# Chunk steps of a Mamba-2 scan: end weights behind the C scaling, products by kind, output weights 2 and 3 fetched and split later

## The edit

SyncE fetches output weight units 2 and 3 at its step 4 instead of ahead of the steps, and units 4 and 5 behind the first two reloads of x instead of at step 6. GpSimd's `end_weight` waits for the C scaling of its chunk. ScalarE splits units 2 and 3 (high part) at steps 5 and 6 instead of 2 and 4, and VectorE (low part) both at step 8, ahead of its gating, instead of at steps 2 and 4. `chunk_y` issues the products by kind: `dsk` of 8 heads, `dec` of 8 heads, `dsk` of 4, `dec` of 4, then `cea` of all 12; it waits for the state only ahead of the second group.

```diff
@@ SyncE
             cea_load(2)
-            for k in (2, 3):
-                unit(U_OUT + k, wv["w_out"][:, :, k * P:(k + 1) * P])
             for q_ in range(2, CH):
...
-                if q_ == 6:
-                    for k in (4, 5):
+                if q_ == 4:
+                    for k in (2, 3):
                         unit(U_OUT + k, wv["w_out"][:, :, k * P:(k + 1) * P])
             for n in range(2):
                 eng.wait_ge(c_sum, (4, 7)[n])
                 eng.dma_start(x[:, 0:YT, cols(n)], x_spill[:, 0:YT, cols(n)]).then_inc(s_back[n], 16)
+            for k in (4, 5):
+                unit(U_OUT + k, wv["w_out"][:, :, k * P:(k + 1) * P])
@@ GpSimd, end_weight
+                wait(eng, c_ready, 2 * (q_ - 1))
                 eng.tensor_tensor(xde[q_ % 2][:, :, :], xdt[q_ % 2][:, :, :],
@@ ScalarE
-                if q_ in (2, 4):
-                    hi_unit(U_OUT, q_ // 2 + 1, 0)
+                if q_ in (5, 6):
+                    hi_unit(U_OUT, q_ - 3, 0)
@@ VectorE
                     scale_c(q_ + 1)
+                if q_ == CH:
+                    w_pair(U_OUT + 2)
                 gate_chunk(q_)
...
-                if q_ in (2, 4):
-                    w_split(U_OUT + q_ // 2 + 1)
@@ TensorE, chunk_y
-                wait(eng, h_upd, q_ - 1)
-                for j in range(YT):
-                    o = a[:, P * j:P * j + P] if j < 4 else b[:, P * (j - 4):P * (j - 4) + P]
-                    heads = [(2 * j + e, o[64 * e:64 * e + 64, :]) for e in range(2)]
-                    for e in range(2):
-                        half = slice(64 * e, 64 * e + 64)
-                        eng.matmul(o[half, :], dsk[half, j, :], xs[half, j, tok], start=True, stop=False)
-                    if j % 3 == 0:
-                        eng.wait_ge(wg_ready, 2 * q_ + j // 3 + 1)
-                    for h, oh in heads:
-                        mm = eng.matmul(oh, xdt[q_ % 2][:, h, :], dec[(q_ - 1) % 3][:, h, :], start=False, stop=q_ == 1)
-                    if q_ > 1:
-                        if j % 3 == 0:
-                            eng.wait_ge(c_ready, 2 * (q_ - 2) + j // 3 + 1)
-                        for h, oh in heads:
-                            mm = eng.matmul(oh, hT[:, HD * h:HD * h + HD], cea[q_ % 2][:, h, :], start=False, stop=True)
+                outs, ends = [], (6, 7, 10, 11)
+                for h0_, h1_ in ((0, 8), (8, HEADS)):
+                    if h0_:
+                        wait(eng, h_upd, q_ - 1)
+                    for h in range(h0_, h1_):
+                        j, half = h // 2, slice(64 * (h % 2), 64 * (h % 2) + 64)
+                        outs.append(a[half, P * j:P * j + P] if j < 4 else b[half, P * (j - 4):P * (j - 4) + P])
+                        eng.matmul(outs[h], dsk[half, j, :], xs[half, j, tok], start=j in (0, 4), stop=False)
+                    for h in range(h0_, h1_):
+                        if h % HG == 0:
+                            eng.wait_ge(wg_ready, 2 * q_ + h // HG + 1)
+                        mm = eng.matmul(outs[h], xdt[q_ % 2][:, h, :], dec[(q_ - 1) % 3][:, h, :], start=False,
+                                        stop=q_ == 1 and h in ends)
+                if q_ > 1:
+                    for h in range(HEADS):
+                        if h % HG == 0:
+                            eng.wait_ge(c_ready, 2 * (q_ - 2) + h // HG + 1)
+                        mm = eng.matmul(outs[h], hT[:, HD * h:HD * h + HD], cea[q_ % 2][:, h, :], start=False, stop=h in ends)
                 mm.then_inc(yd_ready, 1)
```

## The program it belongs to

```python
def ssd_chunked(x, dt, a, bm, cm, h0, chunk):
    acs = jnp.cumsum(dtc * a, axis=2)
    decay = jnp.exp(jnp.where(causal, acs[l] - acs[s], -jnp.inf))
    scores = jnp.einsum('bclgn,bcsgn->bclsg', cc, bc)
    wgt = scores[..., None] * decay * dtc[:, :, None]
    y_diag = jnp.einsum('bclsgk,bcsgkp->bclgkp', wgt, xc)
    decay_end = jnp.exp(acs[:, :, -1:] - acs) * dtc
    states = jnp.einsum('bclgn,bclgk,bclgkp->bcgkpn', bc, decay_end, xc)
    def step(h, inp):
        st, dec = inp
        return h * dec[..., None, None] + st, h
    h_last, h_prev = lax.scan(step, h0, ...)
    y_off = jnp.einsum('bclgn,bcgkpn,bclgk->bclgkp', cc, h_prev, jnp.exp(acs))
...
y = y + xs * d_skip          # then gate by silu(z), norm
out = concat([pool_out, y]) @ w_out
```

## Baseline

| what | value |
| --- | --- |
| time, median of 3 | 2360.21 us (2357.85 to 2360.32) |
| profiled execution | 2359.61 us, span 2357.8 us |
| granted TensorE clock, mean | 0.996 |
| PE busy | 2322.9 us, 99% of the span |
| DVE / ACT / POOL busy | 52% / 25% / 3% |
| chunk steps, first product of step 1 to last product of step 8 | 1109.75 to 1180.66 us |

### Profiler output for the unedited kernel

One profiled execution on the slowest core, in us unless ns is written; L12 is line 12 of the kernel. 1 busy time (PEld: TensorE's weight loads), 2 busy tenths in 40 slices (PEclk: granted clock), 3 DMA queues, 4 the chain that ended last, 5 costly groups with the idle time before them and its releaser, 6 DMA issues.

```text
span 2357.8 us, 37288 instructions
## 1 busy us (share of the span) xinstructions
PE 2322.9 (99%) x15084; PEld 2246.7 (95%) x15084; DVE 1219.8 (52%) x2337; ACT 593.7 (25%) x1020; POOL 59.0 (3%) x100
## 2 busy tenths in 40 slices
PE   7999999999999999999999999999999999999999
PEld 7999999999999999985799988999999999999998
DVE  6544444444445775465867435256444444444445
ACT  6111111111112332245523134141211211111112
POOL 0000000000000000022300000000000000000000
PEclk9999999999999999998999999999999999999999
DMA  4111111111111421067424334311111111111111
GB/s 148 45 46 36 53 36 53 53 48 41 36 53 37 126 61 40 28 174 239 158 81 128 125 108 152 105 51 37 54 40 49 53 53 36 39 50 44 45 36 75
DMA packets 185421, 169.23 MB, mean 72 GB/s; under 512 B 6659, under 2 KB 165137, under 8 KB 185065
## 3 DMA queue, kind: packets, MB, share of 16 engines
q1 hardware_dynamic: 185329, 167.94, 22.9%
HBM read 147.98 MB, written 20.04 MB: 71 GB/s over the span
## 4 chain that ended last, share of the span: by engine, by line
PE 61%; DVE 2%; ACT 1%; DMA 0%; issue 0%; SPq 0%; DVEq 0%; ACTq 0%
PE bank L2265 17%; PE bank L2266 17%; PE bank L2267 17%; PE bank L2860 1%; PE bank L2872 1%; PE bank L2756 1%; PE bank L2760 1%; PE bank L2964 1%; PE bank L2892 1%; PE bank L2765 0%; PE bank L2881 0%; DMA out_mem_k_prompt_dram<-kst 0%; PE bank L2914 0%; PE bank L2776 0%; PE bank L2697 0%
## 5 line engine op out<-in xcount | busy, mean ns | idle before, releaser
L2265 PE MATMUL bank<-h_hi,w_hi 128*128 128x352 f32 x3120 | 1011.2, 324 | 5.7 <-DVE h_lo L1351 2.8
L2266 PE MATMUL bank<-h_lo,w_hi 128*128 128x352 f32 x3120 | 1000.5, 321 | 0.0
L2267 PE MATMUL bank<-h_hi,w_lo 128*128 128x352 f32 x3120 | 1000.1, 321 | 0.0
L2265 PEld LDWEIGHTS bank<-h_hi,w_hi 128*128 128x128 f32 x3120 | 586.0, 188 | 7.8 <-DVE w_lo L1322 3.2
L2266 PEld LDWEIGHTS bank<-h_lo,w_hi 128*128 128x128 f32 x3120 | 587.2, 188 | 0.0
L2267 PEld LDWEIGHTS bank<-h_hi,w_lo 128*128 128x128 f32 x3120 | 585.6, 188 | 0.0
L1416 DVE SCALAR_TENSOR_TENSOR x<-bank,x 128x352 f32<-128x352 f32 x528 | 276.3, 524 | 187.6 <-PE bank L2267 187.3
L2265 PE MATMUL bank<-mid_hi,w_hi 128*128 128x352 f32 x1056 | 341.3, 323 | 1.2 <-DVE x L1416 1.2
L2266 PE MATMUL bank<-mid_lo,w_hi 128*128 128x352 f32 x1056 | 338.3, 320 | 0.0
L2267 PE MATMUL bank<-mid_hi,w_lo 128*128 128x352 f32 x1056 | 338.0, 320 | 0.0
L1322 DVE TENSOR_TENSOR w_lo<-w_raw,w_hi 128x1024 fp32r<-128x1024 f32 x190 | 230.5, 1241 | 46.1 <-ACT w_hi L862 44.0
(11 more groups left out here) (333 smaller groups left out, 1462.8 us busy)
## 6 DMA issues: line engine op xcount, KB each, us to landing
w_raw<-in_w_gate_dram SPq DMA_DIRECT2D x44, 512.0 KB, 3.9
w_raw<-in_w_up_dram SPq DMA_DIRECT2D x44, 512.0 KB, 4.7
w_raw<-in_w_down_dram SPq DMA_DIRECT2D x44, 512.0 KB, 4.2
w_raw<-in_w_in_dram SPq DMA_DIRECT2D x18, 512.0 KB, 4.7
x_spill<-x SPq DMA_DIRECT2D x6, 1408.0 KB, 6.2
kring<-in_cache_mem_k_dram SPq DMA_DIRECT2D x8, 1024.0 KB, 5.0
vring<-in_cache_mem_v_dram SPq DMA_DIRECT2D x8, 1024.0 KB, 4.9
dec<-acs_row SPq DMA_DIRECT2D x8, 768.0 KB, 5.9
```

Of the source, the lines that this page charges most:

```text
L2265: eng.matmul(out, a_hi, b_hi, start=first, stop=False)
L2266: eng.matmul(out, a_hi, b_lo, start=False, stop=False)
L2267: return eng.matmul(out, a_lo, b_hi, start=False, stop=last)
```

## Timing with the edit

Change in run time: -0.43%.

The changed kernel takes 2350.64 us (median of 6 runs, 2348.16 to 2351.96), the kernel before 2360.64 us beside it (2357.85 to 2363.17). The ratio is 0.9957, with a 95% interval of 0.9947 to 0.9967: 10.1 us faster, 7.8 to 12.5. The prediction was 2355.0 us with 2351.3 as its low end: the direction held, the gain was about twice the forecast.

What follows compares the result with a forecast made beforehand. TensorE was taken to set the pace in the middle chunk steps; 4.5 us from fewer shape changes plus a few tenths each at steps 1 and 8 made about 5 us: 2355.0 us, range 2351.3 to 2358.0.

Steps and rivals of the forecast that it cites:

- the price of a change of shape: TensorE's chunk steps: changing there and back costs 0.10 + 0.04 us; four fewer save 0.56 us per step, 4.5 over eight.
- A second term, step 1: TensorE's first chunk step: it may gain more than the others, by a few tenths of a microsecond.
- VectorE's relief: Moved end weights and low splits shorten VectorE by a microsecond or more per step, the time by nothing, leaving TensorE room.
- The late wait for the state: Chunk step 8: TensorE no longer waits for the state at its start, a gain of a few tenths.
- The late splits: VectorE's two low splits moved to step 8: they fall into time in which nobody waits and cost nothing.
- The way to the other side: Step 8: splits outlast TensorE's products, delaying last gating, state and output projection; without order gain, some 2 us lost: 2362.2 us.
- The overlap of 64x64 products: TensorE's chunk steps: long runs of 64x64 products might also overlap one another, up to about 3 us more gain.

## Afterwards

### Why the prediction was wrong in size and right in direction

The change made the kernel 10.1 us faster (ratio 0.9957, interval 0.9947 to 0.9967), and about 5 us were forecast. All of it is in the chunk steps: from the first product of step 1 to the first product of the output projection they took 78.6 us before and 67.4 after.

**The main cause** is the number of changes between 64x64 and 128x64 products on TensorE. Grouped by kind, a step has four of them, counting that into the next kind of work, instead of twelve, and its products take 4.53 us instead of 5.72. With all of the new code but the skip and decay products taken pair of heads by pair, twelve changes again, they took 5.72 us and the kernel 2359.2 us, against 2360.4 before. The rule stands in the Trainium skill, TensorEngine Tiling (Array Packing), under Key Properties: switching the tiling mode drains TensorE, switching tiles doesn't. The trace agrees: no weights are loaded for 0.17 us at each of these changes, and between products of one shape there is no such gap.

**The step that failed: the price of a change of shape.** The prediction took the time from the first decay product of a pair to its first state product, 0.27 us for four instructions, as the time without a change, and so found 0.14 us for changing there and back, 0.56 us per step. In a long run four instructions take only 0.21 us (16 loads in 0.85 us). The 0.27 held part of the price: behind a change the first product starts together with its weight load, in a run 0.11 us after it, so the distance from the one to the other was no running rate. Measured, eight changes fewer gave 1.19 us per step, 0.30 for there and back: twice the forecast. Eight steps at 1.19 us make 9.5 us, where 4.5 were put into the sum. The gap of 0.17 us was to be seen in the trace before, at each change of shape, and not between the decay and the state products, which have one shape and write one tile (weight loads, step 4):

```profile
1136.64 0.19 PEld L2756 LDWEIGHTS bank<-xs,dsk 64*64 64x64 f32 x4
1137.00 0.20 PEld L2760 LDWEIGHTS bank<-dec,xdt 128*64 128x64 f32 x4 [0.17 <-issue]
1137.17 0.25 PEld L2765 LDWEIGHTS bank<-cea,hT 128*64 128x64 f32 x4
1137.59 0.19 PEld L2756 LDWEIGHTS bank<-xs,dsk 64*64 64x64 f32 x4 [0.17 <-issue]
```

**A second term, step 1.** The sum gave it a few tenths beyond the others. Followed along TensorE, the 11.2 us of the chunk steps are 4.05 from the first product of step 1 to that of step 2 (11.55 to 7.50), 6.56 from there to step 8 (57.38 to 50.82: six times 1.19, less what TensorE waits for the state of step 1), and 0.58 from there to the output projection. Step 1 gave so much because all its products ran at the lower clock in the kernel before, where a change of shape leaves 0.33 us, and because the clock was back at the upper level 3.1 us behind its first product instead of 9.8. Why it was back sooner was not settled. Not all of the 4.05 reaches the end: the state of step 1, which VectorE makes, comes 1.26 us sooner (9.66 us behind the first product instead of 10.92), and TensorE then waits 0.57 us for it. This 1.26 us may be the clock's alone: with the products by pairs, twelve changes, but the clock at the upper level when step 1 began, the state came 9.70 us behind the first product.

**VectorE's relief: worth nothing by itself, some 4 us beside the new order.** It was forecast that shorter weighing and the moved splits save VectorE a microsecond or more per step and the time nothing, but leave room for a faster TensorE. Both held. With everything but the order of the products changed the kernel took 2359.2 us, ratio 0.9997, and its steps stayed at TensorE's 9.88 us. With the order alone, VectorE, at 8.94 us in its plain steps and 10.06 in those with a split, became the engine that sets the pace; TensorE waited 4.7 us for the state, and the kernel was 5.9 us faster instead of 10.1. With only the end weights of the changed kernel put back beside the weighing, a step took 8.93 us instead of 8.18 and the kernel was 6.4 us faster. What the forecast left out is how much room is needed: its sum was made for TensorE alone, and it named neither VectorE's old length of 8.94 us nor its new one. TensorE's new pace of 8.69 lies between the two. In the changed kernel VectorE doesn't wait for TensorE from the state of step 1 to the last one, and those stretches last as long as VectorE's work; so the mechanism of the gain is in part one that the forecast did not sum.

**Why the weighing is shorter.** Two weighings took 2.58 us when GpSimd's end weights ran beside them and 1.83 us when they ran behind the C scaling, beside the gating that reads PSUM. GpSimd's own time didn't change (1.47 us). The Trainium skill, SBUF — State Buffer, under two separate sides, says that VectorE's operations with two SBUF inputs and GpSimd's that read SBUF lock each other out of a shared pair of ports for a whole instruction. The trace agrees in kind: two low splits that take 1.2 us each as a median over the whole kernel take 4.49 us together at the last step, beside GpSimd's state scaling and squares, and the squares themselves take 1.99 us where they took 0.99.

**The late wait for the state: more than the few tenths that the prediction gave it.** Its size is open. With the wait put back at the front and all else as changed, the chunk steps were 1.7 us longer in the trace; the timed runs say 6.4 us faster than before instead of 10.1, a loss that the intervals of the two leave between about 0.5 and 7 us. The trace shows how it comes about: TensorE starts step 2 only when the state is there, 1.6 us idle, and is not ahead of it later.

**The late splits: forecast to cost nothing, and they cost under a microsecond.** The sum took them to fall into time in which nobody waits. In the changed kernel they hold the last gating by about 0.75 us: it starts 0.87 us behind the products (1171.51, 1172.38), where the kernel before needed 0.12, and TensorE is idle for 0.68 us ahead of the last state. The way to the other side, that with no gain from the order these splits lose some 2 us, did not come about: with the late splits and the old order the kernel took 2359.2 us, and the stretch from the state of step 7 to the output projection 10.27 us against 10.28 before. The splits' 4.49 us fit beside the old products of 5.72 us, not beside the new ones of 4.53, which TensorE starts 1 us ahead of them. The splits alone were not taken out of the changed kernel, so the 0.75 is a reading of the trace.

**The overlap of 64x64 products**, named as a possible 3 us more, does not show: 16 loads of 64x64 take 0.85 us, as do 16 of 128x64.

### What to carry to other kernels

On TensorE, count changes of the product's shape as a cost of their own, and take the time of a product from the longest run of one shape, never from the distance between two starts beside a change. Before a gain on the engine that sets the pace is summed, write down the length of the loop on the next engine too: here it lay 0.9 us under the old pace and 0.3 above the new one. Work that is slack today, such as an operation slowed by a neighbour, can then be worth its full length: 0.75 us of slower weighing made every step 0.75 us longer.

### What the runs showed of the hardware that was not expected

- A change from 64x64 to 128x64 products or back, and from 128x64 to 128x128, left 0.17 us without weight loads at the upper clock and 0.33 at the lower, in the kernel before, the changed one and the one by pairs. From 128x128 to the first 64x64 product of a step the gap was smaller, 0.12 us. Float32 products with 64 columns of weights and 128 columns of data ran at 53 ns for each instruction in a run (0.85 us for 16), whether 64 or 128 rows deep; with 128 columns of weights two took 0.22 us.
- The granted clock of TensorE fell to 0.50 (the lower level of 1.2 GHz) 7 to 9 us ahead of step 1 in every trace, within a stretch of 32x512 products beside full DMA traffic. It was back at about 1116 us before, 1112 changed and 1106 with the end weights put back; by pairs it was back at 1106 and fell again at 1110. The start, from the first product of step 1 to its state, hung little on it: 9.66 us in all four kernels with the products by kind, whether the clock was back at 1106 or at 1112, and 9.70 by pairs; only the old order, at the lower clock for longest, took 10.92 and 10.71. Why the clock came back sooner in some was not settled.
